# Moving the LayerNorm apply into the next pass's short-convolution loop, with a second pair of statistics banks

**Profile.** One profiled execution on the slowest core, in us unless ns is written; L12 is line 12 of the kernel. 1 busy time (PEld: TensorE's weight loads), 2 busy tenths in 40 slices (PEclk: granted clock), 3 DMA queues, 4 the chain that ended last, 5 costly groups with the idle time before them and its releaser, 6 DMA issues.

```text
span 4143.7 us, 62216 instructions; the slowest of 8 cores (4109.2 to 4143.7 us)
## 1 busy us (share of the span) xinstructions
PE 3330.5 (80%) x19800; PEld 1974.5 (48%) x19800; DVE 1859.5 (45%) x4165; ACT 1944.7 (47%) x3465; POOL 732.2 (18%) x959
## 2 busy tenths in 40 slices
PE   4899689689589779878858968977967896896894
PEld 3455356356245445435534534644634553563563
DVE  1623633643463463363355355346346336436434
ACT  2723833742662482382364257257248237427423
POOL 1211111121122022121111112212112111211210
PEclk7789899899799989989979989989989998998997
DMA  6577378378368558757826646745755572773672
GB/s 125 57 79 85 42 82 97 42 81 96 43 66 86 58 62 88 76 59 78 94 32 79 82 51 72 92 62 63 90 74 63 72 92 33 83 99 39 78 100 91
DMA packets 563776, 304.42 MB, mean 73 GB/s; under 512 B 17430, under 2 KB 558230, under 8 KB 563458
## 3 DMA queue, kind: packets, MB, share of 16 engines
q0 software_dynamic: 557440, 278.96, 59.2%
q1 hardware_dynamic: 6018, 21.48, 1.6%
HBM read 568.74 MB, written 10.58 MB: 140 GB/s over the span
## 4 chain that ended last, share of the span: by engine, by line
PE 63%; DVE 15%; issue 8%; ACT 8%; DMA 5%; DVEq 1%; POOL 0%; ACTq 0%; SPq 0%; POOLq 0%
PE ps L662 20%; PE ps L565 19%; PE ps L384 9%; PE ps L714 4%; PE ps L435 3%; DMA wring<-w_in 3%; DVE tf L779 3%; PE ps L624 2%; DVE tb L586 2%; ACT tf L461 2%; DVE tf L782 2%; DVE tf L498 1%; DVE tf L764 1%; DMA stage<-xin 1%; PE ps L455 1%
## 5 line engine op out<-in xcount | busy, mean ns | idle before, releaser
L565 PE MATMUL ps<-xb,wring 128*128 128x352 bf16 (+1 forms) x6144 | 1024.3, 325 | 103.3 <-DVE c3h L590 69.5
L565 PEld LDWEIGHTS ps<-xb,wring 128*128 128x128 bf16 x6144 | 603.3, 100 | 499.6 <-issue 156.5
L384 PE MATMUL ps<-xb,wring 128*128 128x352 bf16 (+1 forms) x3072 | 582.4, 356 | 86.2 <-ACT tf L754 57.3
L662 PE MATMUL ps<-xb,wring 128*128 128x352 bf16 (+1 forms) x3072 | 506.8, 318 | 15.7 <-DMA wring<-w_in 15.4
L284 POOL DMA_DIRECT2D wring<-w_in x384 | 341.6, 894 | 876.5 <-PE ps L565 573.0
L384 PEld LDWEIGHTS ps<-xb,wring 128*128 128x128 bf16 x3072 | 326.0, 108 | 332.0 <-issue 135.7
L634 DVE TENSOR_TENSOR qb<-tf,ps 128x352 bf16<-128x352 f32 (+1 forms) x192 | 102.2, 532 | 644.1 <-PE ps L624 566.7
L662 PEld LDWEIGHTS ps<-xb,wring 128*128 128x128 bf16 x3072 | 300.1, 98 | 190.7 <-issue 20.2
L673 ACT ACTIVATE tf<-ps,parT 128x352 f32<-128x352 f32 (+1 forms) x192 | 108.0, 563 | 579.5 <-DVE mb L685 553.3
L679 DVE TENSOR_TENSOR tf<-tf,ps 128x352 f32<-128x352 f32 (+1 forms) x192 | 102.2, 532 | 510.3 <-PE ps L662 489.6
L575 ACT ACTIVATE tf<-ps,parT 128x352 f32<-128x352 f32 (+1 forms) x192 | 107.7, 561 | 458.9 <-PE ps L565 275.2
(11 more groups left out here) (113 smaller groups left out, 4432.5 us busy)
## 6 DMA issues: line engine op xcount, KB each, us to landing
wring<-w_in POOLq DMA_DIRECT2D x384, 512.0 KB, 13.1
wring<-w_ro POOLq DMA_DIRECT2D x48, 512.0 KB, 7.6
wring<-w_co POOLq DMA_DIRECT2D x48, 512.0 KB, 9.1
wring<-w_o POOLq DMA_DIRECT2D x48, 512.0 KB, 10.5
stage<-xin SPq DMA_DIRECT2D x17, 512.0 KB, 4.0
y<-stage SPq DMA_DIRECT2D x17, 512.0 KB, 2.7
st_out<-stage SPq DMA_DIRECT2D x4, 408.0 KB
stage<-st_in SPq DMA_DIRECT2D x4, 384.0 KB, 7.4
```

Source lines behind the costliest of these rows:

```text
L384: ins = pe.matmul(ps[:, bank, 0:N], wring[:, slot, k, ci * 128:(ci + 1) * 128], xb[:, k, toff:toff + N], start=(k == 0), stop=(k == NCH - 1))
L565: ins = pe.matmul(ps[:, bank, 0:N], wring[:, slot, k, cc_ * 128:(cc_ + 1) * 128], xb[:, k, toff:toff + N], start=(k == 0), stop=(k == NCH ...
L662: ins = pe.matmul(ps[:, bank, 0:N], wring[:, slot, k, jj * 128:(jj + 1) * 128], src[:, k, toff:toff + N], start=(k == 0), stop=(k == NCH - 1))
```

**Timings so far.**

| what | before |
|---|---|
| time, median of 2 runs | 4161.97 us (4137.55 to 4186.39) |
| time of the profiled execution | 4145.33 us |
| its span, slowest core (all: 4109.2 to 4143.7) | 4143.7 us |
| TensorE matmul busy | 3330.5 us, 80% |
| VectorE busy | 1859.5 us, 45% |
| ScalarE busy | 1944.7 us, 47% |
| chain that ended last | PE 63%, DVE 15%, issue 8%, ACT 8%, DMA 5% |
| granted TensorE clock, mean of that core | 0.912 |

**Computes.**

```python
z = x @ w_in + b_in                  # 8 column groups of 1024
xr, gr, cb, cc, ch, gc, g_rnn, g_conv = split(z)
xr_c = causal_conv4(xr) + conv4_b
y_rnn  = (rglru(xr_c) * silu(gr)) @ w_rnn_out
y_conv = (cb * causal_conv3(cc * ch) * silu(gc)) @ w_conv_out
m = sigmoid(g_rnn) * y_rnn + sigmoid(g_conv) * y_conv
x = LayerNorm(ALPHA * x + m @ w_out) * ln_g + ln_b
```

**Patch.** The apply of the LayerNorm (multiply by A, add B, then scale and shift per channel) leaves `ph3`. A pass leaves its two tiles on a list, and the short-convolution loop of the next pass works them off, one chunk of both tiles in each of its first 8 iterations. The third pass of a layer applies everything at its own end. The apply works in place in `x32` instead of through a scratch tile; A and B lie in the staging buffer, as the scratch tiles are used by the stages between. The statistics of the second tile get banks 4 and 5 of their own, and the statistics of the first tile are worked out behind the second chunk of the second tile's projection, not ahead of its first.

```diff
@@ -347,6 +347,38 @@
 
 
         itctr = {"rnn": 0, "conv": 0, "ph2": 0, "ph3": 0}
+
+        nrm = stage[:].rearrange("p a d -> p (a d)").rearrange("p (s n) -> p s n", n=512)
+        pending_norm = []
+
+        def ph3_norm_chunk(u, si, j, ll):
+            segs = TILES[u][2]
+            Av, Bv = nrm[:, 2 * si, :], nrm[:, 2 * si + 1, :]
+            SK = ("stg", si)
+            for (kind, g0, n, l0) in segs:
+                P.op("dve", lambda e, g0=g0, n=n, l0=l0: e.tensor_tensor(
+                    out=x32[:, j, g0:g0 + n], in0=x32[:, j, g0:g0 + n], in1=Av[:, l0:l0 + n], op=ALU.mult),
+                    reads=[("x32", u, j), SK], writes=[("x32", u, j)])
+            for (kind, g0, n, l0) in segs:
+                P.op("dve", lambda e, g0=g0, n=n, l0=l0: e.tensor_tensor(
+                    out=x32[:, j, g0:g0 + n], in0=x32[:, j, g0:g0 + n], in1=Bv[:, l0:l0 + n], op=ALU.add),
+                    reads=[("x32", u, j), SK], writes=[("x32", u, j)])
+            for (kind, g0, n, l0) in segs:
+                P.op("act", lambda e, g0=g0, n=n: e.activation(
+                    out=x32[:, j, g0:g0 + n], in_=x32[:, j, g0:g0 + n], func=AF.Identity,
+                    bias=par(ll, 20, j), scale=par(ll, 19, j)),
+                    reads=[("x32", u, j)] + PARK, writes=[("x32", u, j)])
+
+        def emit_deferred(j):
+            for (u, si, ll) in pending_norm:
+                ph3_norm_chunk(u, si, j, ll)
+            if j == NCH - 1:
+                del pending_norm[:]
+
+        def flush_deferred():
+            if pending_norm:
+                for j in range(NCH):
+                    emit_deferred(j)
 
         def run_layer(l, gi0):
             gi = gi0
@@ -548,6 +580,7 @@
                         it = itctr["conv"]
                         itctr["conv"] += 1
                         par_ = it % 2
+                        civ = cp * 4 + its.index((u, c))
                         N, np_, has_s = seg_views(u)
                         toff = TILES[u][1]
                         lt = u % 2
@@ -616,6 +649,8 @@
                             out=sgc[:, 0:N], in0=ps[:, b, 0:N], scalar=par(l, 2, c), in1=sgc[:, 0:N],
                             op0=ALU.add, op1=ALU.mult),
                             reads=[("ps", b_cb), SGC] + PARK, writes=[SGC])
+                        if pending_norm and civ < NCH:
+                            emit_deferred(civ)
 
                         def pe2(u=u, c=c, par_=par_, N=N, np_=np_, has_s=has_s, ub=ub, UB=UB, b_v=b_v, sgc=sgc,
                                 SGC=SGC, toff=toff, lt=lt, sbase=sbase):
@@ -691,9 +726,8 @@
                 swo = gslots[gi]
                 gi += 1
                 nxt = (l, pa + 1) if pa < npass - 1 else ((l + 1, 0) if l + 1 < depth else None)
-                b_S1, b_S2 = 2, 3
-
-                def ph3_loop1(u, swo=swo, cast_pa=None):
+                def ph3_loop1(u, si, swo=swo, cast_pa=None, hook=None):
+                    b_S1, b_S2 = 2 + 2 * si, 3 + 2 * si
                     N, np_, has_s = seg_views(u)
                     toff = TILES[u][1]
                     lt = u % 2
@@ -742,12 +776,17 @@
                                 ps[:, b_S2, 0:N], ones[:, 0:128], vsq[:, 0:N], start=(j == 0), stop=(j == NCH - 1)),
                                 reads=[VSQ, ("ones",)], writes=[("ps", b_S2)])
                         pend_s = smm
+                        if hook is not None and j == 1:
+                            hook()
                     pend_s()
 
                 def ph3_stats(u, si):
                     N, np_, has_s = seg_views(u)
-                    mean, msq, Av, Bv = (tf[:, 8 + 4 * si + i, :] for i in range(4))
-                    MEAN, MSQ, AK, BK = (("tf", 8 + 4 * si + i) for i in range(4))
+                    b_S1, b_S2 = 2 + 2 * si, 3 + 2 * si
+                    mean, msq = tf[:, 8, :], tf[:, 9, :]
+                    MEAN, MSQ = ("tf", 8), ("tf", 9)
+                    Av, Bv = nrm[:, 2 * si, :], nrm[:, 2 * si + 1, :]
+                    SK = ("stg", si)
                     P.op("dve", lambda e: e.tensor_scalar(out=mean[:, 0:N], in0=ps[:, b_S1, 0:N],
                                                           scalar1=1.0 / D, scalar2=None, op0=ALU.mult),
                          reads=[("ps", b_S1)], writes=[MEAN])
@@ -762,39 +801,19 @@
                                                        bias=epst[:, 0:1], scale=1.0),
                          reads=[MSQ, ("eps",)], writes=[MSQ])
                     P.op("dve", lambda e: e.reciprocal(out=Av[:, 0:N], in_=msq[:, 0:N]),
-                         reads=[MSQ], writes=[AK])
+                         reads=[MSQ], writes=[SK])
                     P.op("dve", lambda e: e.scalar_tensor_tensor(out=Bv[:, 0:N], in0=mean[:, 0:N], scalar=-1.0,
                                                                  in1=Av[:, 0:N], op0=ALU.mult, op1=ALU.mult),
-                         reads=[MEAN, AK], writes=[BK])
-
-                def ph3_norm(u, si):
-                    N, np_, has_s = seg_views(u)
-                    segs = TILES[u][2]
-                    Av, Bv = tf[:, 8 + 4 * si + 2, :], tf[:, 8 + 4 * si + 3, :]
-                    AK, BK = ("tf", 8 + 4 * si + 2), ("tf", 8 + 4 * si + 3)
-                    for j in range(NCH):
-                        tt = tf[:, 6 + (j % 2), :]
-                        TT = ("tf", 6 + (j % 2))
-                        for (kind, g0, n, l0) in segs:
-                            P.op("dve", lambda e, j=j, g0=g0, n=n, l0=l0, tt=tt: e.tensor_tensor(
-                                out=tt[:, l0:l0 + n], in0=x32[:, j, g0:g0 + n], in1=Av[:, l0:l0 + n], op=ALU.mult),
-                                reads=[("x32", u, j), AK], writes=[TT])
-                        P.op("dve", lambda e, tt=tt: e.tensor_tensor(
-                            out=tt[:, 0:N], in0=tt[:, 0:N], in1=Bv[:, 0:N], op=ALU.add),
-                            reads=[TT, BK], writes=[TT])
-                        for (kind, g0, n, l0) in segs:
-                            P.op("act", lambda e, j=j, g0=g0, n=n, l0=l0, tt=tt: e.activation(
-                                out=x32[:, j, g0:g0 + n], in_=tt[:, l0:l0 + n], func=AF.Identity,
-                                bias=par(l, 20, j), scale=par(l, 19, j)),
-                                reads=[TT] + PARK, writes=[("x32", u, j)])
+                         reads=[MEAN, SK], writes=[SK])
 
                 u0, u1 = tl_list
-                ph3_loop1(u0, cast_pa=(nxt[1] if nxt is not None else None))
-                ph3_stats(u0, 0)
-                ph3_loop1(u1)
-                ph3_norm(u0, 0)
+                flush_deferred()
+                ph3_loop1(u0, 0, cast_pa=(nxt[1] if nxt is not None else None))
+                ph3_loop1(u1, 1, hook=lambda: ph3_stats(u0, 0))
                 ph3_stats(u1, 1)
-                ph3_norm(u1, 1)
+                pending_norm.extend([(u0, 0, l), (u1, 1, l)])
+                if pa == npass - 1:
+                    flush_deferred()
 
             return gi
 
```

**Predicted.** The prediction took TensorE's wait for VectorE, busy with LayerNorm apply and statistics, as the limit at pass boundaries. Boundaries save 123 us, last passes lose 6, conv iterations 13: 104 us, from 4162 to 4058 us, range 4010 to 4115.

**After the run.** New time over old: 0.9672, so faster.

The changed kernel is faster: the ratio to the kernel before is 0.9672, 95% interval 0.9651 to 0.9693. With the median of 10 runs before, 4132.4 us, that is 3997 us, 135 us less. In 6 of the 11 runs after, one die or both ran at a lower granted clock and the time was over 1.5% longer; the ratio leaves out such runs of either kernel, and so the plain median after, 4071.94 us, stands well above 3997. The prediction had 4058 us, with a range from 4010 to 4115.

What follows compares the result with a forecast made beforehand.

Steps and rivals of the forecast that it cites:

- conv4 would start 15.4 us sooner: At boundaries inside a layer, only 5.6 us of statistics and about 1 us of eviction remain; 8 of 12 boundaries, 123 us.
- The sum: Whole kernel: 123 - 6 - 13 = 104 us saved, from 4162 to 4058 us.
- The price of the moved work in the short-convolution loop: In 64 conv iterations, ScalarE passes two activations before freeing the next bank, costing 13 us in all.
- 0.2 us per iteration: Short-convolution loop: estimated delay from ScalarE's two added activations of 0.65 us before it frees the next bank.
- the idle time of VectorE would hide most of the work: Short-convolution loop: VectorE idles 4.30 us before the product, so most of its added 2.1 us per iteration should be hidden.
- The last passes of the layers: Each layer's end: all 16 pieces follow the second statistics, 5.6 plus 17.0 against 21.1 us; 1.5 us lost, 6 us for four.
- The strongest way to a slower kernel: In-order ScalarE and VectorE delay all 64 conv iterations by 3.4 us, 218 against 117 us; about 4263 us; slower by over 2%: 0.04.
- The base: Whole kernel: the time before the change, 4162 us, from which the forecast subtracted its gain.
- lets the projections run at once: At a pass boundary, the second pair of statistics banks lets the projections run without waiting; no separate size given.

**Why the prediction was right about the cause and too small in size.**

The main cause of the measured outcome, 0.9672 of the time before, is that the LayerNorm apply left the boundary between two passes. There it held up the first conv4 of the next pass by 18.8 us into the second pass (25.5 us after the first projection before, 6.7 after, means of the four layers on one core) and by 15.7 us into the third (22.0 and 6.3), four times each: 138 us. With the apply deferred but the old single pair of statistics banks the kernel took 0.9678 of the time before; with the new banks but the apply at the end of each pass it took 1.0081. The deferral is all of it.

Point by point:

- The forecast that conv4 would start 15.4 us sooner held at the boundary that it was read from (15.7 us). The step that failed is taking that one boundary, from the second to the third pass, for all eight. The first pass's second tile has two segments, so its apply takes more instructions, 1.42 us per chunk and not 1.06, and conv4 into the second pass came 25.5 and not 22.0 us after the first projection. The term of 15.4 us, where 18.8 were saved, was 3.4 us too small at four boundaries, 14 us.
- The sum had no term for TensorE's clock. In the kernel before, conv4 began after a wait and its four matmuls took 1.33 us, at the lower level of 1.2 GHz; after the change they take 0.76 us, and the second tile's projections follow 3.9 us behind conv4's start, not 5.3 to 5.4 us. That is 1.4 us at 8 boundaries, 11 us. It is the clock and not the hand-off: in the kernel before with the waits filled by matmuls on constants, the same stretch took 4.1 us where the filling lasted nearly to conv4, and still 5.3 us where TensorE had idled 5.2 us. The Trainium skill, "TensorE: Matmul & The Clock Gate", section "Part 1: The HAM clock gate", says that the throttled state is the default and activity releases it; the trace agrees, with a granted share of 0.62 over the stretch of waits into the third pass before and 1.00 over the filled one.
- The price of the moved work in the short-convolution loop, forecast as 13 us, was 7 us: 2.2 us per layer in the second pass, -0.4 in the third, where single layers differ by more than that. The forecast rested on 0.2 us per iteration, a figure that no row or run shows; the 7 us come to 0.1 us per iteration. The forecast that the idle time of VectorE would hide most of the work was right, for the reason given: its idle time ahead of the product fell from 644.1 to 527.9 us over the kernel, and TensorE's waits at that loop's projections stayed at 101.3 us (103.3 before).
- The last passes of the layers, which still apply at their end, were forecast to lose 6 us; their projection stages lost 4 us. Those of the other passes, for which the sum had nothing, lost 6 us.
- The strongest way to a slower kernel, every iteration held up by 3.4 us, did not come. It does elsewhere: with the same work in the recurrent loop, where ScalarE is busy 90% of the time, that stage grew by 11.4 and 8.3 us (second and third pass of the first layer) for 11.1 and 8.1 us more work of ScalarE, and the kernel took 0.989 of the time before.
- The base was off as well, by the chance of which two runs were known. The forecast subtracted from 4162 us, the median of two runs, 4137.55 and 4186.39; the median over 10 runs is 4132.4 us. Of the 61 us between the forecast of 4058 and the 3997 us measured, 30 come from the base and 31 from the gain (135 against 104). The two terms above, the boundary of another shape and the clock, make 25 of these 31, and the lower price in the loop 6.

The forecast also said that the second pair of banks "lets the projections run at once". It does, and it is worth nothing: in the kernel with the banks but the apply at the end of each pass, TensorE's wait of 57.3 us for the statistics bank is gone, and its wait ahead of conv4 is 186.7 us against 94.3 before, as the apply still stands ahead of the eviction. With the apply deferred, the projections run without a gap on the old single pair too. The Trainium skill, "Perfetto Trace Analysis", section Matmul Optimizations, advises to use all 8 PSUM banks for parallelism; here more banks paid nothing by themselves (1.0081 of the time before), because VectorE, which must read the projections' banks before conv4, was the limit.

**What to carry to other kernels.**

Read at a stage boundary which engine's queue stands between two matmuls, and move from there what the next stage doesn't need; where to is decided by the busy share of the engines in that stage, not over the span (ScalarE: 47% of the span, 90% of the recurrent stage, 38% of the short convolution). A buffer that frees the first of two waits in a row was worth nothing here, as the second had the same cause. Before one boundary is multiplied by the number of boundaries, one of another shape should be read too, and the matmuls behind a long wait should be priced at the clock that their rows show.

**What the runs showed of the hardware.**

TensorE's granted clock was kept up by matmuls that do no useful work. In the kernel before, with 96 matmuls on constants put into its two waits at a boundary, the granted share over the 27 us into a third pass rose from 0.62 to 1.00, and the stretch behind it, from conv4 to the second tile's projections, fell from 5.4 to 4.1 us. The two kinds of boundary differed in how long TensorE had idled right ahead of conv4. Into a second pass, where the wait is longer and the same filling left TensorE idle for 5.20 us, conv4's four matmuls took 1.33 us, as in the kernel before, although the share over the whole stretch had risen from 0.72 to 0.89. Where the idle time was 2.03 us (filled, into the third pass), or 1.27 and 1.77 us (the changed kernel), they took 0.76 us.
